# A Hymba-style layer on eight cores: attention tiles 0 to 2 moved behind the others, x transfers from the start, and new orders on every engine

## The chip, the cores and the metric

One Trainium2 chip, all eight cores. Each core computes one of eight batch elements, with the same program and the same weights, and the cores exchange nothing. The metric is the device time of the slowest core in microseconds.

## The reference

One layer, D = 1024, 2048 latent tokens and 256 context tokens per batch element:

```
hx = modulate(rmsnorm(x), sh_a, sc_a)          # shifts and scales from silu(c) @ w_ada
u  = hx @ w_in                                  # q,k,v,o of 4 mLSTM heads x 128; 16 gates; 8 query, 2 kv heads x 64
q_m, k_m = silu(dwconv3(u_qk))                  # convolution over tokens, width 3
h_m = mlstm_forward + mlstm_backward            # chunked scans, exponential input gate, start state from the context
y_m = h_m * rsqrt(mean(h_m^2) + eps) * gain * sigmoid(o)
y_a = softmax over {|i-j| <= 128, all context, sink} of rope(q) rope(k) times v
x  = x + g_a * ([y_m, y_a] @ w_out)
a, val = split(modulate(rmsnorm(x), sh_f, sc_f) @ w_up)      # 2 x 2816 columns
x  = x + g_f * ((gelu(dwconv3(a)) * val) @ w_down)
out = rmsnorm(x)
```

## The kernel before

Each core holds everything of its batch element in SBUF. Tokens are cut in 16 latent tiles and 2 context tiles of 128. There are 22 column groups of 128 for the up projection and 5 groups of 410 tokens for convolutions.

Five engines run five instruction streams. Each stream is written out by hand as a string: in PE_PLAN two characters are one operation and the PSUM bank it writes (eight banks of 512 F32), in ACT_PLAN, DVE_PLAN, POOL_PLAN and SP_PLAN one character is one stage. `taken` hands to each letter the next item of its list; `NO` numbers the items, and every wait counts a semaphore up to such a number. An engine executes its string strictly in order, so a stage that waits holds all behind it.

TensorE's letters, in the order in which they first appear: a and A (modulation, first from `wada`, then by quarters from `adst`), t (transposes of normalized x), k (attention k, v and gates), q (attention queries), c (convolution input), s (a 128x128 score slot for all eight heads), p (product with attention v of one tile, over its four or five slots), v, o, K and C (mLSTM v and o projections, key transpose, state product), r and R (gates of the residual spread over partitions), S, f, h, B, b (backward sweep over tiles 15 to 0: masked scores, forward and backward output, state, key transpose), O (out projection, two halves for a tile), T (second transposes), u and w (up projection, the convolved and the multiplied half), d (down projection).

Four stages follow each other. **Start:** GpSimd's queue loads, in this order, the first two sixths of w_ada as eight tiles `wada` (line 1273), `wkvg`, `wq` 4 and 5, `wqa`, `wq` 6 and 7, a first quarter `adst`; these transfers convert F32 to BF16. `wq` 0 to 3 follow at line 1299 after the modulation. SyncE loads x tiles at line 1458 into three buffers:

```python
if n == 1:
    w.wait_ge(d_ada1, 64)
if n > 3:
    w.wait_ge(a_xn, n - 3)
```

ScalarE squares and scales each tile (lines 778 and 783) into one of eight `xnb`, GpSimd computes the power between them, TensorE transposes, ScalarE and VectorE modulate into `hxT`. `rope` (line 1508) multiplies by tables `ropet` that come in four parts. **Middle:** convolutions, slots, v, o and the forward states, mixed. ScalarE takes the exponential of a slot into one of seven buffers `pT` (line 849), VectorE masks two of the five slots of a tile (line 1090) and divides the product (line 1106) into `yat`, and SyncE transposes that into `ya`. After the last v and o, `wout` is loaded in two halves (line 1360) and VectorE multiplies it by the gate (line 1111). **Sweep:** for each tile from 15 down, VectorE masks S into `sTm` (line 1165), f and h are summed into `hsum`, ScalarE squares into `hsq` (line 911), VectorE sums (line 1198), GpSimd adds the epsilon (line 1414) and takes the power (line 1417), ScalarE scales into `ytm` (line 919), SyncE transposes it into one of three `ymT` (line 1496), and O needs it. `sTm` 1 and `ymT` 1 and 2 lie where `pT` 5 and 6 lie; so the second S and the second `ymT` wait for the last attention product. **Up and down:** u and w of 22 column groups, d in four groups of column groups; the first 15 u use two buffers `fac`, the later ones four. At the end the final norm and the stores.

Of the kernel before, what the change touches and what calls it, by code (L numbers as in the profile page):

```python
# [13 lines left out]
D = 1024  # L14
# [11 lines left out]
ARENA = 207 * 1024  # L26
GW = 410
# [58 lines left out]
def kblocks(T):  # L86
# [10 lines left out]
SLOTS = [(T, kblk, mi) for T in range(NT) for kblk, mi in kblocks(T)]  # L97
# [16 lines left out]
    pv=range(NT),  # L114
# [27 lines left out]
def of(kind, pick=None):  # L142
# [24 lines left out]
    "Q": ("qkcw", [0]), "x": ("pow", of("x")), "k": ("kr", of("kvg", lambda i: i >= NCT)), "q": ("qr", of("qa")), "D": ("cout", of("conv", by_pool)), "1": ("ones", of("v")),  # L167
    "V": ("vw", of("st")), "s": ("dec", of("st")), "b": ("vwb", of("hb")), "f": ("vwf", of("hf")), "B": ("bdec", of("bst")),
    "y": ("og", of("hb")), "H": ("hp", of("hb")), "n": ("np", of("n")), "d": ("wdb", range(NCG)), "z": ("fp", of("fin")), "Z": ("fx", of("fin", by_act)),
# [3 lines left out]
    "x": ("x", of("x")), "r": ("rope", range(4)), "l": ("late", [0]), "k": ("kr", of("kvg")), "q": ("qr", of("qa")), "p": ("yat", of("pv")),  # L173
# [17 lines left out]
    "d7u2w6d7w6d7d2u6d7u2d7w6d7u2w3d7w3d2d3u7d6u3d6w7d2u6w3d2w3d2d6d3d2d6d3d2d6d3d2"
)
ACT_PLAN = (
    "xXxXxXtxkXktxxkXkcXxcCXCxxXXtxXxkxXkkXtxkxcXXxctXCcCcxckkxXxXCCkXksstsssCkkckckCkCgcckcgCCsgCsvssccCscCcssCcCsscCcCvsCcc"
    "sss0csCCCcs0cssvsCCscc0CsCcs0cssvsCcCc0CC0csosscC0ssCovscsCsssccos0CsCosscsoC0scssvsosc0sosssso0sssssCccCocsCC0vscCoscCs"
    "sCoc0ov0oC0ooosssrrvsssssssss0bbss0fbhbBfyBhfbhyBbfnyBhfbyBhnNfyNhbnBbfyBnTNhfNybnhnBbfyTBNuhfuNyUUbnBnhfTNyBhfbNbyBhfby"
    "BhfynnhTNuBfyNUBnhnfTyuhNuNUyuUUnnuTNNUnnuTuNNUUuuTUUuuUUuuUUuuUUuuUUuuUUuuUUuRURuUuUuuUUuuUUuuUUuUuUuUuUuUuUuUuuUUuuUUu"
    "uUUuuUUuuUUuuUUuuUUuuUUuUuuUUuUuUuuUUuUuUuUuUuUuUuUuuUUuuUUuuUUuuUUuuUUuuUUuuUUuUuuUUuUuUuUuUuUuUuUuUuUuUuuUUuuUUzuUzZzu"
    "uUzUZuzUzuZuUzUuUzZzuuUzUZuzUzzzzz"
)  # L200
DVE_PLAN = (
    "aatkktkkcCcDCqtttqqkkkqktqqcCctCtktcDqkccCCCqkqkDqOtttqkqmkqqkqckqcCkCkDcccCCgCDpDvmmKKcCcpCcDCcCmDcvCsmcKKcCsCDpcCcCvmm"
    "scKCDDsKpcAACcCmAmsDcKcCsCDKvpcAACcCmmAsKcDcsvCCpKDscAAComcCAKmDopcACDmmsccCCovKpAoAmmscCopKcCmmsoAcpCAomvKmsopDAmAmsccC"
    "CDKcDCocpCcoCKDmsDovsKrcrsCooKomKpmvoomspwmmSswpmwwSSwfwhBwHfpwBhfSHhBSHxfBxhfSHxBhSxHfSxxhxBHfTBxxxhfSHxxhBSHfTBxxhfSHu"
    "uUUxxBhfBSHhfGTBHShSBHfxxxhxxHfSThxxBHfSxuxUxBhfGTHGxhxuHUuUGuGUxxTRuGUxxGTuUuUGGTuuUUGGuUuGUuGUuGUuGUuGUuGUuGUuGUuGUuGU"
    "uGUuGUuGUuGUGuUuGUGuUudUddddddddddddddddGddddddGudUudUGudUGudUGudUGudUGudUGduGUduGUuGUuGUuGUuGUuGUuGUuGUuGUuGUuGUuGUuGUu"
    "GUuGUuGUuGUuGUGuUudUddddGddddddGddddudUdGddddudUdGudUuGUdudUGudUGudUGudUGudUGduGUduGUuGUuGUuGUuGUuGUuGUuGUuGUuGUuGUuGUuG"
    "UGuUudUdddGddddddGdddddudUGdddudUuGUdudUGudUGduGUduGUdudUGduGUduGUduGUdudUGuGUuGUuGUGuUudUdGdZuGUdGddduUZduGUdGudUGddZdu"
    "UduUGdZuGUdGddduUZduGUdGudUGddZdddZddZdddZZZ"
)  # L210
# [14 lines left out]
def build():  # L225
# [13 lines left out]
    rope_d = inp("rope", [128, NT, 2, 64])  # L239
    cst_d = inp("consts", [128, 4, 128])  # L240
    wada_d = inp("w_ada", [6, 128, KC, 1024])
    wqk_d = inp("w_qk", [8, 128, KC, 128])
    wkvg_d = inp("w_kvg", [128, KC, 272])
    wqa_d = inp("w_qa", [KC, 128, 512])
# [47 lines left out]
    nhalf = A("nhalf", [128, 4], F32)  # L292
    gainh = A("gainh", [128, 512], F32)
# [40 lines left out]
    ropet = at("ropet", [128, NT, 2, 64], F32, R0)  # L334
    wkvg = at("wkvg", [128, KC, 272], BF16, R1)
    wqa = at("wqa", [128, KC, 512], BF16, R2)
    xbuf = [at("xbuf%d" % i, [128, D], F32, R3 + 4096 * i) for i in range(3)]
# [30 lines left out]
    hsq = at("hsq", [128, 4, 128], F32, R4)  # L368
    ytm = at("ytm", [128, 512], BF16, R4 + 2048)
# [19 lines left out]
    def sems(names):  # L389
# [5 lines left out]
    d_rope = sems("d_rope0 d_rope1 d_rope2 d_rope3")  # L395
    d_x = sems("d_x0 d_x1 d_x2")
# [27 lines left out]
    g_vwb, g_vwf, g_bdec, g_og, g_hp, g_np, g_wdb, g_fp, g_fx = sems(  # L424
        "g_vwb g_vwf g_bdec g_og g_hp g_np g_wdb g_fp g_fx")


# [339 lines left out]
    def scalar(e):  # L767
# [3 lines left out]
        for stage, i in taken(ACT_PLAN, ACT_STAGES):  # L771
# [876 lines left out]
```

## Time and profile before

| | |
|---|---|
| median of 3 runs | 933.09 us (931.23 to 933.82) |
| the profiled execution, its time | 938.34 us |
| its span, slowest core (core 4) | 936.7 us |
| spans of the eight cores | 921.4 to 936.7 us |
| TensorE busy | 828.5 us |
| VectorE, ScalarE, GpSimd busy | 595.8, 470.4, 366.4 us |
| mean granted TensorE clock, core 4 | 0.958 |

The span runs from the first to the last instruction of the slowest core. Busy time of an engine is the union of its instructions. Where a row names a stretch as A:B, it is in microseconds from the start of the span. A transfer's time to landing is counted from its issue.

### The profile page before, as it was taken

The page shows a single profiled execution, that of the slowest core. Times are in us where ns is not written, and L with a number is a line of the kernel's source. Part 1 is how long each engine was busy: PE and PEld are TensorE (multiplying, and loading weights), DVE is VectorE, ACT ScalarE, POOL GpSimd, SP SyncE. Part 2 cuts the span into 40 slices and gives each one's busy share as a digit, 9 for nine tenths or more (in the row PEclk, how much of TensorE's full clock was granted, in tenths as well). Part 3 has the DMA queues.
Part 4 walks back from the last instruction along what each step waited for, and adds up shares of the span by engine and source line. Part 5 has one row for each costly group of instructions (what it writes and reads, how often), then busy time and mean ns, then how long its engine had stood idle before and what let it go on. Part 6 is the DMA issues. An engine that isn't in the chain of part 4 may idle for free.

```text
span 936.7 us, 17644 instructions; the slowest of 8 cores (921.4 to 936.7 us)
## 1 busy us (share of the span) xinstructions
PE 828.5 (88%) x5658; PEld 450.7 (48%) x5658; DVE 595.8 (64%) x1180; ACT 470.4 (50%) x826; POOL 366.4 (39%) x450
## 2 busy tenths in 40 slices
PE   0267998999999748789999999999999999999996
PEld 0135564545554435455555544555445554555442
DVE  0035686878758598779766555556656556666667
ACT  0457747676866747898783411233213331224553
POOL 4224575677335659787330430061000240001334
PEclk9987998999999969999999999999999999999998
DMA  9998657198760563323574211152101611000223
GB/s 139 210 211 172 152 74 114 22 116 100 84 59 7 79 127 89 87 63 108 115 123 85 45 23 24 23 91 45 23 0 24 110 25 23 1 1 12 90 113 157
DMA packets 67849, 74.22 MB, mean 79 GB/s; under 512 B 32176, under 2 KB 51632, under 8 KB 67760
## 3 DMA queue, kind: packets, MB, share of 16 engines
q0 software_dynamic: 29696, 37.79, 27.6%
q1 hardware_dynamic: 38064, 35.32, 14.9%
q8 instruction: 47, 0.77, 0.3%
q14 instruction: 42, 0.34, 0.1%
HBM read 95.60 MB, written 8.39 MB: 111 GB/s over the span
## 4 chain that ended last, share of the span: by engine, by line
PE 77%; DMA 9%; DVE 5%; issue 4%; ACT 3%; POOL 2%; SPq 1%; POOLq 0%; DVEq 0%; ACTq 0%
PE pp L538 53%; PE pp L735 16%; PE pp L616 2%; PE pp L629 2%; DMA wada<-w_ada 2%; DMA ropet<-rope 2%; DMA xbuf<-ctx 1%; DMA adst<-w_ada 1%; DMA xbuf<-x 1%; DMA x<-x 1%; DMA ymT<-ytm 1%; PE pp L571 1%; DVE sTm L1165 1%; ACT pT L849 1%; ACT xnb L783 1%
## 5 line engine op out<-in xcount | busy, mean ns | idle before, releaser
L538 PE MATMUL pp<-hxT,wub 128*128 128x410 bf16 (+3 forms) x1760 | 327.6, 344 | 1.4 <-ACT ktmb L887 1.0
L538 PEld LDWEIGHTS pp<-hxT,wub 128*128 128x128 bf16 x1760 | 173.4, 99 | 148.5 <-issue 8.6
L962 ACT ACTIVATE fac<-pp,ffcw 128x410 f32<-128x410 f32 (+1 forms) x110 | 75.8, 689 | 166.1 <-PE pp L538 164.7
L1231 DVE SCALAR_TENSOR_TENSOR fac<-pp,ffcw,fac 128x410 f32<-128x410 f32 (+2 forms) x110 | 70.7, 643 | 111.2 <-ACT fac L962 111.0
L969 ACT ACTIVATE fac<-fac 128x410 f32<-128x410 f32 (+1 forms) x110 | 59.5, 543 | 114.1 <-DVE fac L1242 113.9
L1262 DVE TENSOR_TENSOR x<-pp,x 128x512 f32<-128x512 f32 x128 | 87.7, 688 | 38.9 <-PE pp L735 37.7
L735 PE MATMUL pp<-wdb,qT 128*128 128x512 bf16 x384 | 104.8, 382 | 0.0
L1375 POOL DMA_DIRECT2D wub<-w_up x22 | 12.4, 564 | 201.7 <-PE pp L538 196.3
L735 PE MATMUL pp<-wdb,kT 128*128 128x512 bf16 x320 | 90.6, 381 | 0.0
L849 ACT ACTIVATE pT<-pp 128x1024 bf16<-128x1024 f32 x78 | 76.8, 1026 | 13.8 <-PE pp L616 13.1
L1242 DVE SCALAR_TENSOR_TENSOR fac<-pp,ffcw,fac 128x410 f32<-128x410 f32 (+1 forms) x110 | 69.9, 637 | 1.4
L538 PE MATMUL pp<-hxT,wq 128*128 128x414 bf16 (+2 forms) x320 | 62.5, 342 | 0.0
L735 PEld LDWEIGHTS pp<-wdb,qT 128*128 128x128 bf16 x384 | 37.7, 98 | 43.6 <-issue 2.6
L1429 POOL TENSOR_TENSOR wdb<-wdb,gfbc 128x1024 bf16<-128x1024 bf16 x22 | 46.5, 2139 | 19.3 <-ACT gfbc L949 10.1
L1383 POOL DMA_DIRECT2D wdb<-w_down x22 | 11.8, 562 | 95.5 <-PE pp L735 89.5
L735 PEld LDWEIGHTS pp<-wdb,kT 128*128 128x128 bf16 x320 | 31.2, 98 | 35.7 <-issue 3.4
L1255 DVE TENSOR_TENSOR qT<-fac,pp 128x410 bf16<-128x410 f32 (+1 forms) x60 | 34.6, 578 | 11.2 <-PE pp L538 7.2
L538 PEld LDWEIGHTS pp<-hxT,wq 128*128 128x128 bf16 x320 | 29.3, 98 | 25.2 <-issue 4.6
L538 PE MATMUL pp<-wout,ymT 128*128 128x512 bf16 x128 | 33.7, 387 | 8.1 <-ACT ktmb L887 1.9
L814 ACT ACTIVATE acc<-pp,qkcw 128x410 f32<-128x410 f32 (+2 forms) x44 | 29.6, 682 | 20.8 <-PE pp L538 20.1
L1255 DVE TENSOR_TENSOR kT<-fac,pp 128x410 bf16<-128x410 f32 (+1 forms) x50 | 29.0, 579 | 16.5 <-PE pp L538 11.1
L1066 DVE SCALAR_TENSOR_TENSOR acc<-pp,qkcw,acc 128x410 f32<-128x410 f32 (+3 forms) x44 | 27.2, 623 | 17.5 <-ACT acc L814 17.2
(190 smaller groups left out, 1392.0 us busy)
## 6 DMA issues: line engine op xcount, KB each, us to landing
wub<-w_up POOLq DMA_DIRECT2D x22, 512.0 KB, 5.3
adst<-w_ada POOLq DMA_DIRECT2D x16, 512.0 KB, 7.4
xbuf<-x SPq DMA_DIRECT2D x16, 512.0 KB, 8.8
x<-x SPq DMA_DIRECT2D x16, 512.0 KB, 3.8
out<-x SPq DMA_DIRECT2D x16, 512.0 KB, 2.6
wdb<-w_down POOLq DMA_DIRECT2D x22, 256.0 KB, 8.7
wada<-w_ada POOLq DMA_DIRECT2D x8, 512.0 KB, 18.0
wq<-w_qk POOLq DMA_DIRECT2D x8, 256.0 KB, 40.5
```

The costliest lines, as they stand in the source:

```text
L538: ins = e.matmul(ps1(b)[:, c0_:c0_ + n], lhs(k), rhs(k), start=(k == 0), stop=(k == KC - 1))
L735: ins = e.matmul(ps1(b), gT[c % 8][:, q_of(T)], wdb[c % 9][:, half * 512:(half + 1) * 512], start=(c == c0_), stop=(c == c1_ - 1))
L814: e.activation(acc[(n - 1) % 4][:, 0:o1 - o0], ps1(bank_of[("conv", i)])[:, o0 - i0:o1 - i0], AF.Identity, bias=qkcw[:, j, 3:4], scale=qkc ...
L849: e.activation(pT[pb][:].rearrange("p a c -> p (a c)"), ps2(bank_of[("slot", i)]), AF.Exp, scale=0.125).then_inc(a_exp, 1)
L962: e.activation(fac[f][:, 0:o1 - o0], ps1(bank_of[("upa", i)])[:, o0 - i0:o1 - i0], AF.Identity, bias=ffcw[:, c, 3:4], scale=ffcw[:, c, 1:2 ...
L969: e.activation(fac[f][:, 0:o1 - o0], fac[f][:, 0:o1 - o0], AF.Gelu_apprx_tanh).then_inc(a_gelu, 1)
L1066: e.scalar_tensor_tensor(ac[:, s:m], ps1(bank_of[("conv", i)])[:, o0 - i0 - 1 + s:o1 - i0 - 1], qkcw[:, j, 0:1], ac[:, s:m], ALU.mult, ALU ...
L1231: e.scalar_tensor_tensor(ac[:, s:m], ps1(bank_of[("upa", i)])[:, o0 - i0 - 1 + s:o1 - i0 - 1], ffcw[:, c, 0:1], ac[:, s:m], ALU.mult, ALU. ...
L1242: e.scalar_tensor_tensor(ac[:, 0:m], ps1(bank_of[("upa", i)])[:, o0 - i0 + 1:o0 - i0 + 1 + m], ffcw[:, c, 2:3], ac[:, 0:m], ALU.mult, ALU. ...
L1255: e.tensor_tensor(gT[c % 8][:, o0:o1], fac[fac_of(n)][:, 0:m], ps1(bank_of[("upv", i)])[:, 0:m], ALU.mult).then_inc(v_g, 1)
L1262: e.tensor_tensor(xs, ps1(bank_of[("down", i)]), xs, ALU.add).then_inc(v_down, 1)
L1429: e.tensor_tensor(wdb[i % 9][:], wdb[i % 9][:], gfbc[:], ALU.mult).then_inc(g_wdb, 1)
```

## The change

- The attention tiles come in the order 3 to 15, 0, 1, 2 (`ATT`), for slots and products. The last ones now stand between the first steps of the sweep. The second S and the second `ymT` wait for `high_pT`, the last product that reads `pT` 5 or 6, in place of all sixteen. `ya` of tile T is awaited by its place in the new order.
- x tiles have four buffers in place of three (the fourth where `Cst` lies), and the first no longer waits for `d_ada1`. `Cst` is zeroed after the last x is normalized, as a stage of GpSimd's order, and not at the start.
- The rope tables are one table of 16 row entries and one column entry (17 x 64 F32 per partition in place of 16 x 128) in one transfer; `rope` reads both with one strided access.
- w_ada from column 2048 on is laid out in quarters of 256 columns, contiguous per partition, and w_qa in two halves, contiguous per partition; the arrangement is made on the host as before for other weights.
- `hsq` has a 129th column per head that holds the epsilon; the sum takes it in, and GpSimd's add at line 1414 is gone.
- `ytm` has two buffers.
- All six order strings are new. In the new GpSimd order the first `adst` and `wq` 0 to 3 come after the x stages. In TensorE's, both a stand first, two c stand ahead of the first k, and u, w and d use all eight banks in looser succession.

```diff
-SLOTS = [(T, kblk, mi) for T in range(NT) for kblk, mi in kblocks(T)]
+ATT = list(range(3, NT)) + list(range(3))
+SLOTS = [(T, kblk, mi) for T in ATT for kblk, mi in kblocks(T)]
...
-    pv=range(NT),
+    pv=ATT,
...
+    high_pT = max(NO["pv"][SLOTS[n][0]] for n in pT_of if pT_of[n] >= 5)
...
 PE_PLAN = (
-    "a0t0t1a2k0k1t0t1k0k1c2c0q0t0t1t2t3q1q0k3k1k0q3k2t0t1q3q4k5q3q2c0c1c6t7k4t0t7t0c1c7q0q5k4k1s6q3q2s0t4s6t5t0t1s4s6k0q1q3k2"
...
+    "a0a0t1t0t2t3c2c3k1k0t4t5k6t7t5k7k4q6t2t5k0k6q1q2c1q7q2q5c3k1q7q2c4t6c5t3t1k4t0c3c1k0k7k2k6q4q5k0q4t5t7t2t6q7q6k2k4q0q7q6"
...
 # tensor
-                w.wait_ge(d_yat[T % 2], 16 * (T // 2 + 1))
+                w.wait_ge(d_yat[(NO["pv"][T] - 1) % 2], 16 * ((NO["pv"][T] - 1) // 2 + 1))
...
 # scalar: y
-                if n > 1:
-                    w.wait_ge(d_ymT[(n - 2) % 3], 16 * ((n - 2) // 3 + 1))
+                if n == 2:
+                    w.wait_ge(v_og, NT)
+                if n > 2:
+                    w.wait_ge(d_ymT[(n - 3) % 3], 16 * ((n - 3) // 3 + 1))
...
 # vector: S
                 if n == 2:
-                    w.wait_ge(p_pv, NT)
+                    w.wait_ge(p_pv, high_pT)
...
 # gpsimd
-        e.dma_start(out=wqa[:], in_=wqa_d.rearrange("k p n -> p k n")).then_inc(d_wqa, 16)
+        e.dma_start(out=wqa[:].rearrange("p (a k) n -> p a k n", a=2), in_=wqa_d.rearrange("a p k n -> p a k n")).then_inc(d_wqa, 16)
...
-        e.memset(Cst[:], 0.0).then_inc(g_sets, 1)
...
+            elif stage == "cst":
+                w.wait_ge(a_xn, NTT)
+                e.memset(Cst[:], 0.0).then_inc(g_sets, 1)
...
-                e.dma_start(out=adst[i % 2][:], in_=wada_d[q][:, :, qu * 256:(qu + 1) * 256]).then_inc(d_adst[i % 2], 16)
+                e.dma_start(out=adst[i % 2][:], in_=wadar_d[q - 2][qu]).then_inc(d_adst[i % 2], 16)
...
+            elif stage == "eps":
+                w.wait_ge(v_cout, len(cv_dve))
+                w.wait_ge(g_cout, len(cv_pool))
+                e.memset(hsq[:, :, 128:129], EPS).then_inc(g_eps, 1)
...
-                e.tensor_scalar(fsm[:, fi, 3, :], fsm[:, fi, 2, :], EPS, None, ALU.add).then_inc(g_own, 1)
-                own += 1
-                w.wait_ge(g_own, own)
-                e.tensor_tensor(fsm[:, fi, 3, :], fsm[:, fi, 3, :], nhalf[:], ALU.pow).then_inc(g_hp, 1)
+                e.tensor_tensor(fsm[:, fi, 3, :], fsm[:, fi, 2, :], nhalf[:], ALU.pow).then_inc(g_hp, 1)
...
 # sync
-                if n == 1:
-                    w.wait_ge(d_ada1, 64)
-                if n > 3:
-                    w.wait_ge(a_xn, n - 3)
-                e.dma_start(out=xbuf[(n - 1) % 3][:], in_=ctx_v[i] if i < NCT else x_v[i - NCT]).then_inc(d_x[(n - 1) % 3], 16)
+                if n > NXB:
+                    w.wait_ge(a_xn, n - NXB)
+                e.dma_start(out=xbuf[(n - 1) % NXB][:], in_=ctx_v[i] if i < NCT else x_v[i - NCT]).then_inc(d_x[(n - 1) % NXB], 16)
...
-                w.wait_ge(a_xn, 3 * i + 1)
-                e.dma_start(out=ropet[:, 4 * i:4 * i + 4, :, :], in_=rope_d[:, 4 * i:4 * i + 4, :, :]).then_inc(d_rope[i], 16)
+                e.dma_start(out=ropet[:], in_=rope_d).then_inc(d_rope, 16)
...
                 if n == 2:
-                    w.wait_ge(p_pv, NT)
+                    w.wait_ge(p_pv, high_pT)
```

## Rows read from the trace of the kernel before

**Rows 1.** The page's first part: busy us, share of the span, instructions.
```profile
PE 828.5 (88%) x5658; PEld 450.7 (48%) x5658; DVE 595.8 (64%) x1180; ACT 470.4 (50%) x826; POOL 366.4 (39%) x450
```
**Rows 2.** Busy time by stage; second column is the stretch's length.
```profile
core 4: us, PE busy (x) PEld busy (x) DVE busy (x) ACT busy (x) POOL busy (x), PEclk, DMA share, GB/s
0.00:42.00 42.00, 5.12 (x140) 5.10 (x141) 1.26 (x6) 7.24 (x10) 12.80 (x31) 1.00 0.96 175
42.00:80.00 38.00, 20.38 (x119) 12.58 (x116) 13.00 (x43) 23.50 (x39) 12.33 (x24) 0.79 1.12 204
80.00:150.00 70.00, 64.73 (x447) 38.80 (x446) 49.32 (x145) 45.09 (x84) 40.87 (x55) 0.94 0.63 117
150.00:311.00 161.00, 155.25 (x1469) 82.32 (x1469) 120.42 (x216) 113.00 (x162) 92.06 (x99) 0.98 0.58 68
311.00:353.00 42.00, 24.25 (x305) 16.94 (x302) 32.46 (x65) 25.37 (x45) 26.93 (x31) 0.81 0.65 117
353.00:450.00 97.00, 81.52 (x667) 48.25 (x666) 80.06 (x214) 81.59 (x190) 75.39 (x95) 0.99 0.33 90
...
500.00:900.00 400.00, 400.00 (x2098) 206.20 (x2097) 240.58 (x393) 121.41 (x204) 73.61 (x66) 0.98 0.20 40
```
**Rows 3.** Waits of TensorE: total us, times, longest.
```profile
PE pp L571 <- ACT xnb L783: 24.9, 4, 16.4
...
PE pp L691 <- DVE sTm L1165: 3.0, 1, 3.0
...
PE pp L558 <- DMA adst<-w_ada: 1.0, 1, 1.0
```
**Rows 4.** Timeline of the start, and the instructions of tile wada.
```profile
20.37 13.97 SPq L1458 DMA_DIRECT2D xbuf<-x  x4
...
45.60 3.79 PE L538 MATMUL pp<-wkvg,hxT 128*128 128x272 bf16 x16 [3.33 <-ACT hxT L796]
...
L1273 POOL DMA_DIRECT2D wada<-w_ada x8: 536/563/774, 1.6 to 5.5; - x8
...
DMA to landing us min/median/max: 8.7/18.0/31.0
```
**Rows 5.** Two stretches of the start, columns as in rows 2.
```profile
4.00:20.00 16.00, 0.00 (x0) 0.00 (x0) 1.09 (x5) 0.88 (x2) 7.96 (x17) 1.00 1.03 152
22.00:36.00 14.00, 0.28 (x11) 0.20 (x8) 0.17 (x1) 3.21 (x4) 0.79 (x2) 1.00 1.02 213
```
**Rows 6.** Groups of TensorE in 150:311: count | busy us, mean ns | idle before.
```profile
L538 PE MATMUL pp<-wv,hxT 128*128 128x512 bf16 x120 | 29.9, 395 | 0.3 <-DVE ktm L1118 0.3
L616 PE MATMUL pp<-ya,kaT 64*128 64x512 bf16 x118 | 20.9, 387 | 2.0 <-DVE Cst L1130 1.0 <-ACT pT L849 0.6 <-DVE acc L1077 0.4
L629 PE MATMUL pp<-va,pT 128*128 128x65 bf16 x440 | 15.7, 196 | 0.6 <-DVE modfm L1011 0.5
```
**Rows 7.** Groups of VectorE in 311:353, columns as in rows 6.
```profile
L1111 DVE TENSOR_TENSOR wout<-wout,gabc 128x1024 bf16<-128x1024 bf16 x8 | 9.9, 1252 | 1.8 <-DMA wout<-w_out 1.8
L1165 DVE TENSOR_TENSOR sTm<-pp,cstf 128x1024 bf16<-128x1024 f32 x4 | 4.8, 1217 | 0.0
L1090 DVE TENSOR_TENSOR pT<-pT,mneg 128x1024 bf16<-128x1024 bf16 x5 | 4.0, 813 | 0.3 <-ACT pT L849 0.2
L1106 DVE TENSOR_TENSOR yat<-pp,pvd 128x512 bf16<-128x512 f32 x4 | 2.8, 692 | 0.6 <-DVE pvd L1100 0.3
```
**Rows 8.** Timeline of GpSimd at the first sum of squares: start, length.
```profile
344.86 0.23 POOL L1414 TENSOR_SCALAR fsm<-fsm 128x4 f32<-128x4 f32 x1
345.24 1.05 POOL L1417 TENSOR_TENSOR fsm<-fsm,nhalf 128x4 f32<-128x4 f32 x1
```
**Rows 9.** The page's transfers: count, KB each, median us to landing.
```profile
wub<-w_up POOLq DMA_DIRECT2D x22, 512.0 KB, 5.3
adst<-w_ada POOLq DMA_DIRECT2D x16, 512.0 KB, 7.4
...
wkvg<-w_kvg POOLq DMA_DIRECT2D x1, 544.0 KB, 35.6
```

More of the change, by code:

```diff
@@ L172 @@
 SP_STAGES = {
-    "x": ("x", of("x")), "r": ("rope", range(4)), "l": ("late", [0]), "k": ("kr", of("kvg")), "q": ("qr", of("qa")), "p": ("yat", of("pv")),
+    "x": ("x", of("x")), "r": ("rope", [0]), "l": ("late", [0]), "k": ("kr", of("kvg")), "q": ("qr", of("qa")), "p": ("yat", of("pv")),
     "1": ("x1", of("n")), "y": ("ym", of("hb")), "F": ("fn", [0]), "Z": ("out", of("fin"))}
 PE_PLAN = (
-    "a0t0t1a2k0k1t0t1k0k1c2c0q0t0t1t2t3q1q0k3k1k0q3k2t0t1q3q4k5q3q2c0c1c6t7k4t0t7t0c1c7q0q5k4k1s6q3q2s0t4s6t5t0t1s4s6k0q1q3k2"
@@ L333, in build @@
     wada = [[at("wada%d_%d" % (q, i), [128, 2, 1024], BF16, (blk(12 + i) if q == 0 else QK_AT + 16384 + 4096 * i)) for i in range(4)] for q in range(2)]
-    ropet = at("ropet", [128, NT, 2, 64], F32, R0)
+    ropet = at("ropet", [128, NT + 1, 64], F32, R0)
     wkvg = at("wkvg", [128, KC, 272], BF16, R1)
     wqa = at("wqa", [128, KC, 512], BF16, R2)
-    xbuf = [at("xbuf%d" % i, [128, D], F32, R3 + 4096 * i) for i in range(3)]
+    xbuf = [at("xbuf%d" % i, [128, D], F32, R3 + 4096 * i if i < 3 else CST_AT) for i in range(NXB)]
     xnb = [at("xnb%d" % i, [128, D], BF16, blk(i)) for i in range(8)]
@@ L367, in build @@
     xn3 = [at("xn3_%d" % i, [128, D], BF16, R3 + 2048 * i) for i in range(2)]
-    hsq = at("hsq", [128, 4, 128], F32, R4)
-    ytm = at("ytm", [128, 512], BF16, R4 + 2048)
+    hsq = at("hsq", [128, 4, 129], F32, R4)
+    ytm = [at("ytm%d" % i, [128, 512], BF16, a) for i, a in enumerate((R4 + 2080, GAIN_AT))]
     ktmb = [at("ktmb%d" % i, [128, 4, 128], BF16, HXC_AT + 1024 * i) for i in range(2)]
@@ L918, in scalar @@
                 for h in range(4):
[L919 removed]
+                    ins = e.activation(ytm[(n - 1) % 2][:, h * 128:(h + 1) * 128], hsum[(n - 1) % 2][:, h, :], AF.Copy, scale=fsm[:, (n - 1) % 4, 3, h:h + 1])
                 ins.then_inc(a_y, 1)
@@ L1495, in sync @@
                 w.wait_ge(a_y, n)
-                e.dma_start_transpose(out=ymT[(n - 1) % 3][:], in_=ytm[:]).then_inc(d_ymT[(n - 1) % 3], 16)
+                e.dma_start_transpose(out=ymT[(n - 1) % 3][:], in_=ytm[(n - 1) % 2][:]).then_inc(d_ymT[(n - 1) % 3], 16)
             elif stage == "fn":
@@ L1562, in _rope_table @@
     inv = 10000.0 ** (-np.arange(16, dtype=np.float64) / 16)
-    tab = np.zeros((L, 2, 64), np.float64)
-    for d in range(64):
-        axis, half, p = d // 32, (d % 32) // 16, d % 16
-        ang = (row if axis == 0 else col) * inv[p]
-        tab[:, 0, d] = np.cos(ang)
-        tab[:, 1, d] = -np.sin(ang) if half == 0 else np.sin(ang)
-    return np.ascontiguousarray(tab.reshape(NT, 128, 2, 64).transpose(1, 0, 2, 3)).astype(np.float32)
+    tab = np.zeros((128, NT + 1, 4, 16), np.float64)
+    for t in range(NT + 1):
+        ang = (row.reshape(NT, 128)[t] if t < NT else col[:128])[:, None] * inv
+        tab[:, t, 0], tab[:, t, 1], tab[:, t, 2], tab[:, t, 3] = np.cos(ang), np.cos(ang), -np.sin(ang), np.sin(ang)
+    return np.ascontiguousarray(tab.reshape(128, NT + 1, 64)).astype(np.float32)
 def _consts():
@@ L1616, in host_maps @@
         "consts": _consts(),
-        "w_ada": _blocks(f(w_ada)[0], 1024),
+        "w_ada": _blocks(f(w_ada)[0][:, :2 * D], 1024),
+        "w_adar": _blocks(f(w_ada)[0][:, 2 * D:], 256).reshape(4, 4, 128, KC, 256),
         "w_qk": _blocks(win[:, :1024], 128),
         "w_kvg": _kp(win[:, _KVG]),
-        "w_qa": np.ascontiguousarray(win[:, _QH]).reshape(KC, 128, 512),
+        "w_qa": np.ascontiguousarray(win[:, _QH].reshape(2, 4, 128, 512).transpose(0, 2, 1, 3)),
         "w_v": np.ascontiguousarray(win[:, 1024:1536]).reshape(KC, 128, 512),
```

108 lines of the change are left out of this document (55 added, 53 removed).

## The prediction

> **What bounds the kernel now.** I read the page's first part, then busy time by stage, then the waits of TensorE, then the start and the two places where TensorE is not full. TensorE is busy 828.5 of 936.7 us, far ahead of VectorE with 595.8 [rows 1]; the 108 us in which it idles are what orders and transfers can win. The stages say where they lie [rows 2]: 36.9 us in 0:42, 17.6 in 42:80, 5.3 in 80:150, 5.8 in 150:311, 17.8 in 311:353 and 15.5 in 353:450; nearly all of the rest is the last stores. From 500 to 900 us it is never idle. The waits of TensorE [rows 3] name normalized rows (24.9 us, 4 waits), the sweep's first masked score tile (3.0) and the streamed weight quarters (1.0).
>
> The profiled execution took 938.3 us, 1.6 over its span and 5.2 over the median of 933.1. I sum differences against 938.3 and take them off 933.1 unchanged.
>
> **The start.** SyncE sends the first x tile only when the first four modulation tiles have landed, at 20.37; the eighth, issued last at 5.5, landed 31.0 us later, so at 36.5; TensorE, which has two blocks of transposes in front of it, does its first projection at 45.60 [rows 4]. The change lets four x tiles go at about 3.4. What they hide: by the time the modulation exists, the first eight tiles are normalized rather than three. What they cost: with almost nothing but GpSimd's queue the core took in 152 GB/s, with both 213 [rows 5]. Eight modulation tiles and eight x tiles of 512 KB are 8.4 MB, 39 us at 213 GB/s, so the modulation lands near 43 instead of 36.5, and the first modulated columns are there near 48, 2.4 us later than now.
>
> The Trainium skill ("DMA: Bandwidth & Descriptors", Queues, rings and completion order) says that each DMA engine takes turns between the queues that have work, and this rule speaks against sending x early. By equal turns the modulation gets half of the 213 GB/s, and its 4.2 MB land near 43, as in the estimate above; with x behind it in one line it would be 36.5.
>
> Next in GpSimd's queue stand wkvg and two wq tiles. wkvg, issued right behind at 6.0, landed 35.6 us later [rows 9], at 41.6, 5.1 us after the modulation for 544 KB. At that pace two wq tiles (512 KB) take 5 us more and wqa (1 MB) 10: wkvg 48, wq 53, wqa 63, the last two wq 68. The new order puts two convolution pieces, which need the wq tiles, ahead of the first k/v/gate projection, so TensorE waits until 53, and then has transposes and five such projections ready until wqa is in. TensorE's 20.4 us of work in 42:80 [rows 2], less two blocks of eight transposes done beforehand (1.9), is 18.5: the state of 80 us is reached near 72. I take 7 of these 8 us, since the order will not be free of stalls. Bounds: a loss of 4 (x tiles 9 to 12 and the rope table, 2.6 MB, go ahead of the weights at 213 GB/s, 12 us) and a gain of 11 (both modulation and weights as now). The four wq tiles and the first weight quarter that are now sent in or before this stretch move behind the x tiles; what covers their absence is the later convolutions and quarters, first needed after 150 us. If that cover fails, it is the 10 us of one load, once. The single rope table (544 instead of 1,024 KB) follows the ninth x tile and lands ahead of 53; VectorE waited for the old one inside the same stretch. The changed access in `rope` has the same elements and form: 0. The memset of Cst moves behind all x work: 1.2 us of a GpSimd with room.
>
> **Attention tiles.** The order of tiles changes to 3 to 15, then 0 to 2. Counted in the two orders, 64 score slots and 12 products stood ahead of the last o projection, now 55 and 10. In 150:311 TensorE is 96% busy [rows 2]; 59 slots cost 20.9 us and 11 products 15.7 [rows 6], so 9 slots are 3.2 us and 2 products 2.9. Against that the last v projection, key transpose and state product now stand ahead of the last o projection: eight matmuls of 0.25 [rows 6] and eight short ones, some 0.1 each by their group, 2.8 us. That stretch gets 3.3 us shorter. Slots and products are added between the last o projection and the first out projection, 311:353, where TensorE has 17.8 us free and takes them for nothing. But there VectorE is the bound: 32.5 of 42 us, and from 325 on nearly without a gap, with eight wout scalings of 1.25, masks of 0.81 and attention outputs of 0.69 [rows 7]. In the new order of VectorE this stretch has four more masks (3.2) and two more outputs with their reciprocals (2.4), and one masked S (1.2), one sum of squares (0.7) and one state sum (0.7) fewer: 3.0 more, against 9.5 us of idle in its early part. I let the idle take it: 0. ScalarE has nine more exponentials, 9 us on 25.4 of 42: it fits. The S, the sum and the last attention output come later instead, 3 us of VectorE among 17 us of idle in 353:450; I take 1 us. Sum: -3.3 + 0 + 1 = -2.3. Bounds: +2 (nothing of the 3.0 absorbed, nor of the 3 that come later) and -9 (TensorE's idle in 311:353 halves, from 17.8 to 8.9).
>
> The finer waits: the second S now waits for the last tile that uses the two late pT buffers instead of all of them, as does the second ym transpose. Behind S stood VectorE's queue, but TensorE's 3.0 us wait for sTm came while VectorE was busy with wout: I take 0, bounds 0 and -3. ym and yat transposes share SyncE's queue: tiles 14 to 16 in the order now stand behind the first y transposes; they are needed last, and what hides them is thirteen out projections.
>
> **Epsilon column and second ytm.** Per step GpSimd loses one add: the pow starts 0.38 us after it [rows 8], 16 times, 6.1 us in all on an engine that is 78% busy in 353:450. It lies on the path from the sum to ym only in steps in which nothing else is late. The reduce reads 516 instead of 512 elements. ScalarE waited for the single ytm 0.5 us in all. I take -1, bounds 0 and -5.
>
> **Weight layouts.** A quarter of w_ada now comes in rows of 8 KB, as w_up does: 512 KB land in 7.4 us the one way and 5.3 the other [rows 9]. TensorE waited 1.0 us in all for quarters [rows 3]: I take -1, bounds 0 and -3.
>
> **The long tail of up and down.** 400 us with no idle TensorE, against 240.6 us of VectorE: a new order can win nothing there, and I take 0. The order is looser: several up products in a row, then their values, over eight banks instead of mostly three.
>
> The sum: -7 -2.3 -1 -1 = -11.3. That is 927.0 for the profiled execution and 921.8 for the median; I say **922**.
>
> **Rivals.** (1) The start gives its gain back: x transfers hold up modulation and wq by 7 us more than I reckon, and the convolution pieces, which need a later weight than wkvg, stand in front in TensorE's order. For it: the DMA share is over 1 up to 80 us [rows 2], so bytes moved ahead push others back. Against: 1.5 MB leave the stretch. Then -4.3: 929. (2) The change does nothing measurable: the start gives its gain back and VectorE, full in 325:353, passes on the moved masks and outputs (3.0), which cancels the 3.3. Then -1 to -2: 932. (3) Slower: the up/down order. Each gate product is followed on its bank by an operation as little as 1.2 us of TensorE's work later, and VectorE must by then have done a product behind whatever its own new order puts first, up to a run of a dozen adds. VectorE has 160 us idle in those 400 [rows 2], which speaks against it, yet the stage is the only one with no slack of TensorE's own: it decides once 13 us of idle appear in 400, 3%, or 0.12 us on each of the 110 pairs. At 0.2 us on each it is 22, so 942.
>
> **How the numbers follow.** Both gains about as reckoned (912 to 926): 0.50. Rival 1 (926 to 930): 0.22. Rival 2 (930 to 936): 0.10. Rival 3 (over 936): 0.18. 0.3% is 2.8 us, about what a measurement of this kernel can tell from no change. Faster takes the first two cases, 0.72; the same 0.09; slower 0.19. The range is 909 to 936: it leaves out rival 3 alone and takes in the low bounds of the start and the attention term; the likeliest case's own range is 912 to 926.
>
> **What would show it.** The modulation tiles' latest landing between 40 and 46 us; TensorE's second stretch of work begins near 53 with a convolution product; its idle time from 42 to 150 falls from 23 to 15 or 16. Twenty-three exponentials between the last o and the first out projection instead of fourteen, that gap 40 to 44 us, VectorE over 80% busy in it. GpSimd's add at the epsilon gone, quarters landing in about 5.3 us. No idle of TensorE in the 400 us before the tail. Wrong it is if idle shows up there, or if TensorE is still idle at 60 us.

## The result and the profile after

The kernel after takes 930.5 us (median of 19), the kernel before 933.1: a ratio of 0.9968 with a 95% interval of 0.9955 to 0.9981, by this ratio 3.0 us faster. On another chip it was 0.9949 (0.9922 to 0.9976). The forecast was 11 us, down to 922. Some executions of either kernel run slower, at a lower granted clock on the cores of one or both dies, and while medians are over all executions, ratios, intervals and the means over timed executions leave these out.

The slowest core's page and its stages, columns as in [rows 1] and [rows 2]:

```profile
PE 817.7 (88%) x5658; PEld 445.6 (48%) x5658; DVE 590.0 (63%) x1180; ACT 466.2 (50%) x826; POOL 359.1 (39%) x435
```

```profile
0.00:42.00 42.00, 2.69 (x96) 2.66 (x97) 1.05 (x6) 10.14 (x14) 11.84 (x29) 1.00 0.97 186
42.00:80.00 38.00, 26.47 (x213) 17.16 (x210) 12.39 (x47) 24.36 (x43) 8.20 (x18) 0.87 0.74 172
80.00:150.00 70.00, 64.45 (x426) 37.36 (x425) 54.49 (x149) 41.23 (x80) 50.70 (x68) 1.00 0.65 122
150.00:311.00 161.00, 148.59 (x1473) 80.49 (x1471) 116.48 (x210) 111.50 (x162) 89.39 (x107) 0.98 0.47 73
311.00:353.00 42.00, 27.22 (x294) 16.57 (x294) 36.49 (x75) 27.31 (x50) 21.87 (x20) 0.80 0.30 68
353.00:450.00 97.00, 84.71 (x656) 49.61 (x657) 76.72 (x205) 79.91 (x184) 69.35 (x81) 0.93 0.43 101
500.00:900.00 400.00, 399.73 (x2137) 208.01 (x2135) 238.72 (x403) 126.37 (x215) 75.70 (x71) 1.00 0.19 38
```

TensorE idles 17.1 us between 42 and 150 (22.9 before). The start itself: what SyncE issued, then TensorE.

```profile
3.41 3.41 SPq L1466 DMA_DIRECT2D xbuf<-x  x4
```

```profile
41.16 1.84 PE L554 MATMUL pp<-sc,wada 128*128 128x2 bf16 x64 [17.55 <-DMA wada<-w_ada]
42.87 3.57 PE L575 MATMUL pp<-identb,xnb 128*128 128x128 bf16 x32
50.11 2.64 PE L542 MATMUL pp<-hxT,wq 128*128 128x412 bf16 x8 [3.67 <-DMA wq<-w_qk]
53.72 2.91 PE L542 MATMUL pp<-hxT,wq 128*128 128x412 bf16 x8 [0.97 <-DMA wq<-w_qk]
56.42 2.42 PE L542 MATMUL pp<-wkvg,hxT 128*128 128x272 bf16 x16
```

The modulation is there at 41, four x tiles having been sent at 3.4; the first convolution product stands ahead of the first k/v/gate projection, and the wait for normalized rows that stood at 16.4 [rows 3] is now one for weights.

One core of one execution is a poor scale for 3 us: this core ended its output projections at 468.1, the other seven between 455.5 and 460.7, and the first profile of the kernel before was granted 0.99 of the clock in up and down, where its second profile and both of the kernel after have 1.00. So I compare means over the eight cores, and two profiles of each kernel (marks in us, each the start of a matmul; "again" are e5 and e9 below):

| | last attention projection | last o | first out | last out | last matmul | end |
|---|---|---|---|---|---|---|
| before | 132.6 | 309.9 | 352.6 | 471.7 | 920.9 | 930.5 |
| before again | 131.6 | 308.0 | 351.3 | 470.5 | 915.2 | 924.9 |
| after | 125.4 | 299.5 | 339.4 | 459.5 | 908.4 | 920.9 |
| after again | 124.8 | 298.8 | 338.9 | 458.2 | 907.0 | 919.5 |

Averaged over the two, the last output projection comes 12.3 us earlier: 7.0 in the start, 2.8 on to the last o, 3.0 in the gap between the last o and the first output projection, -0.5 in the sweep. Then 4.2 us are given back in up and down (444.7 before, at the full clock; 448.9 after) and 2.9 behind the last matmul (9.6; 12.5). The kernel's time goes by the slowest core, some 7 us above the mean in both kernels.

Both losses have rows. In the last 60 us of the kernel after TensorE waits for VectorE three times, 3.1 us, where "before again" shows no wait:

```profile
PE pp L739 <- DVE x L1269: 1.5, 1, 1.5
PE pp L739 <- DVE kT L1262: 1.3, 1, 1.3
PE pp L542 <- DVE x L1269: 0.3, 1, 0.3
```

The other is the closing DRAIN of GpSimd, an instruction with which each engine ends the program. Instructions of the closing line of kernel.py: engine, duration in ns (least, median, greatest), start. The kernel before, then the kernel after:

```profile
L1539 POOLq DRAIN  x1: 5816/5816/5816, 930.7 to 930.7; - x1
L1539 DVEq DRAIN  x1: 1299/1299/1299, 932.2 to 932.2; - x1
L1539 SPq DRAIN  x1: 7/7/7, 936.2 to 936.2; - x1
```

```profile
L1546 POOLq DRAIN  x1: 8672/8672/8672, 922.0 to 922.0; - x1
L1546 DVEq DRAIN  x1: 1297/1297/1297, 923.6 to 923.6; - x1
L1546 SPq DRAIN  x1: 7/7/7, 927.6 to 927.6; - x1
```

SyncE's starts when the last store has landed. Before, GpSimd's ended 0.3 us after that; now it ends 3.1 us after it, at 930.7, and so does the program. The list of waits puts this wait down to TensorE's queue ("SPq L1546 <- PEq L1546: 3.3"), whose own DRAIN was over at 918.8; the durations say whose it was.

### The profile page after: what moved, and what is told of

Read it like the earlier page. It is cut to its first block, busy times and chain, and to the rows that moved or that the text cites. A ratio compares the mean times of both kernels' runs of the same rounds, so it can differ in the third digit from the quotient of the medians.

```text
span 930.9 us, 17547 instructions; the slowest of 8 cores (916.7 to 930.9 us)
## 1 busy us (share of the span) xinstructions
PE 817.7 (88%) x5658; PEld 445.6 (48%) x5658; DVE 590.0 (63%) x1180; ACT 466.2 (50%) x826; POOL 359.1 (39%) x435
## 3 DMA queue, kind: packets, MB, share of 16 engines
q0 software_dynamic: 14592, 37.79, 24.9%
## 4 chain that ended last, share of the span: by engine, by line
PE 66%; DMA 12%; DVE 7%; issue 6%; POOL 4%; ACT 4%; SPq 1%; DVEq 0%; POOLq 0%; ACTq 0%
PE pp L542 43%; PE pp L739 16%; DMA xbuf<-x 4%; DMA ya<-qrb 2%; PE pp L620 2%; DMA xbuf<-ctx 1%; DMA kaT<-krb 1%; PE pp L633 1%; DMA wout<-w_out 1%; DMA x<-x 1%; ACT pT L853 1%; POOL cth L1342 1%; DMA ymT<-ytm 1%; POOL qrb L1333 1%; PE pp L712 1%
## 5 line engine op out<-in xcount | busy, mean ns | idle before, releaser
L542 PE MATMUL pp<-hxT,wub 128*128 128x410 bf16 (+3 forms) x1760 | 315.2, 337 | 0.5 <-DVE x L1269 0.3
L542 PEld LDWEIGHTS pp<-hxT,wub 128*128 128x128 bf16 x1760 | 170.5, 98 | 139.1 <-issue 6.3
L1238 DVE SCALAR_TENSOR_TENSOR fac<-pp,ffcw,fac 128x410 f32<-128x410 f32 (+2 forms) x110 | 68.4, 639 | 28.1 <-ACT fac L968 28.1
L542 PE MATMUL pp<-hxT,wq 128*128 128x414 bf16 (+2 forms) x320 | 65.1, 352 | 10.4 <-DVE v L1141 5.3
L1249 DVE SCALAR_TENSOR_TENSOR fac<-pp,ffcw,fac 128x410 f32<-128x410 f32 (+1 forms) x110 | 66.6, 636 | 0.9
L542 PE MATMUL pp<-wout,ymT 128*128 128x512 bf16 x128 | 36.9, 415 | 5.2 <-DMA ymT<-ytm 4.4
L620 PE MATMUL pp<-ya,kaT 64*128 64x512 bf16 x156 | 28.1, 407 | 12.0 <-DVE Cst L1136 4.6
L554 PE MATMUL pp<-sc,wada 128*128 128x2 bf16 x128 | 3.7, 165 | 39.3 <-DMA wada<-w_ada 39.3
## 6 DMA issues: line engine op xcount, KB each, us to landing
wq<-w_qk POOLq DMA_DIRECT2D x8, 256.0 KB, 27.6
```

The costliest lines, as they stand in the source:

```text
L542: ins = e.matmul(ps1(b)[:, c0_:c0_ + n], lhs(k), rhs(k), start=(k == 0), stop=(k == KC - 1))
L620: ins = e.matmul(ps2(b)[:, hk * 512:(hk + 1) * 512], kaT[64 * hk:64 * hk + 64, kblk * 128:(kblk + 1) * 128], ya[T][64 * hk:64 * hk + 64, : ...
L1238: e.scalar_tensor_tensor(ac[:, s:m], ps1(bank_of[("upa", i)])[:, o0 - i0 - 1 + s:o1 - i0 - 1], ffcw[:, c, 0:1], ac[:, s:m], ALU.mult, ALU. ...
L1249: e.scalar_tensor_tensor(ac[:, 0:m], ps1(bank_of[("upa", i)])[:, o0 - i0 + 1:o0 - i0 + 1 + m], ffcw[:, c, 2:3], ac[:, 0:m], ALU.mult, ALU. ...
```

## The experiments

The last column of this table is the mean span of the eight cores over the timed executions, less that of the kernel before in the same session. For the kernel after it is -4.1 (e9). Each of these differences has a standard error of 0.3 to 0.5, and e5, the kernel before against itself, came out at +0.3; where two of them are subtracted, below, 1 us is about what can be told from nothing.

| | median us | ratio to before (95%) | cores' mean |
|---|---|---|---|
| e1 | 929.8 | 0.9978 (0.9954 to 1.0002) | -2.7 |
| e2 | 934.5 | 1.0024 (0.9999 to 1.0050) | +3.7 |
| e3 | 933.1 | 1.0008 (0.9983 to 1.0034) | +0.2 |
| e4 | 946.6 | 1.0147 (1.0096 to 1.0198) | +17.0 |
| e5 | 931.6 | 1.0009 (0.9974 to 1.0043) | +0.3 |
| e6 | 924.9 | 0.9934 (0.9908 to 0.9960) | -7.4 |
| e7 | 936.5 | 1.0045 (1.0022 to 1.0068) | +1.4 |
| e8 | 934.0 | 1.0010 (0.9985 to 1.0035) | +1.6 |
| e9 | 927.3 | 0.9949 (0.9922 to 0.9976) | -4.1 |
| e10 | 922.9 | 0.9898 (0.9849 to 0.9946) | -8.7 |
| e11 | 924.4 | 0.9937 (0.9918 to 0.9957) | -7.6 |
| e12 | 931.8 | 0.9990 (0.9958 to 1.0022) | -0.7 |
| e13 | 947.6 | 1.0133 (1.0116 to 1.0150) | +13.9 |
| e14 | 933.9 | 0.9996 (0.9980 to 1.0012) | -1.0 |
| e15 | 934.5 | 0.9982 (0.9966 to 0.9998) | -0.5 |

**Orders joined (e1 to e4).** A first guess was that the new order of up and down eats the gain.

```diff
 # e1: the kernel after; e2: the kernel before, with the roles exchanged
 # PE_PLAN, ACT_PLAN, DVE_PLAN, POOL_PLAN, from up unit 98 and down product 96 on
-<the kernel's own order>
+<the other kernel's order>
```

> The changed kernel, in which the last part (up products from number 99, down products from 97, their VectorE and ScalarE stages and the final norm) runs in the order of the kernel before. Theory: the changed kernel reaches its last up product some 7 to 8 us earlier at equal clock and gives back 6 from there to the end, because late adds and gate products of VectorE stop TensorE and the stores bunch. Then the stretch from the last up product to the end falls from 26 to 20 us, and the time to about 5 to 6 us under the changed kernel, 924 to 926. Rival: the longer end comes from the start or the sweep (x tiles or weights late), whatever the last order: then no change, 930 to 931.

> The kernel before, in which only that last part runs in the order of the changed kernel. Theory: 5 to 6 us slower than the kernel before, 938 to 939, with 26 us from the last up product to the end. Rival (the end is longer for another reason): within 1 us of the kernel before, 933.

e2 is 3.7 us slower by the cores' mean: from the last output projection to the last matmul it takes 448.2 in place of 444.7, with the same three waits of TensorE (1.5, 1.3 and 0.3) in its last group. So the new last group costs some 3.5 us. e1 seemed to deny it, but TensorE idles 3.4 us in 800:850, at the join: where the orders were cut they had not issued the same work, and the join stalled for as much as the old last group saves.

```diff
 # e3: the kernel after, from up unit 15 on in the order of before
 # e4: the kernel after up to conv unit 12 and the last q projection, then the order of before, tiles 0 to 15
-ATT = list(range(3, NT)) + list(range(3))
+ATT = list(range(NT))
```

(The edit of `ATT` is in e4 alone.)

> The changed kernel with the whole up and down stage (up products from number 16 on, all down products, the final norm) in the order of the kernel before. Theory: the same as with the last group alone, 924 to 926, since TensorE was never idle in 500 to 900 us in either kernel. Rival: the rest of the stage costs or wins too; then it differs from the last group alone by more than 1.5 us.

> All host layouts, buffers and the epsilon column of the changed kernel and its order up to the twelfth convolution piece and the last attention projection; from there the order of the kernel before, with attention tiles in their old order. Theory: the start is worth 5 to 7 us, so 926 to 928, with the first v projection some 10 us earlier than now or less, as slots that stood among the projections now follow them. Rival: the earlier start is lost before the out projections, 931 to 933.

e3 has at most 0.2 us of idle in its last group but 5.4 at its own join, in 480:500. e4 reached the last attention projection at 125.4, exactly as the kernel after, and then idled 27.6 us up to the last o (11.6 in the kernel after, 9.8 before). Both orders are written for a state of all five engines, and a piece of one behind a piece of the other meets another state. These two measure the join, and neither theory is decided by them.

**The end (e5 to e8, e15).**

```diff
 # e6 on the kernel after, e15 on the kernel before; e5 is the kernel before unchanged
             elif stage == "fp":
                 n = NO["fin"][i]
+                if n == 1:
+                    e.drain()
```

> The kernel before, unchanged, run a second time so that its profile at an ordinary clock and its cores' spans stand beside those of the kernel after. Theory: the first profiled execution of the kernel before (938.3) was dearer than its median because of the clock granted from 500 us on; here up and down should show a granted clock near 1.00, the last output projection should end within 3 us of 471 (mean of the eight cores), GpSimd's last DRAIN should take 5.8 us, and the time should be within 0.3% of the kernel before. Rival: the first profile was ordinary and the median came from something else; then the clock from 500 us on is again 0.99 or less and the profiled time again 4 us above the median.

> The kernel after, with one DRAIN more on GpSimd, ahead of its first step of the final norm, where it waits some 15 us for ScalarE. In the kernel after GpSimd's last DRAIN takes 8.67 us and ends last of all (5.82 in the kernel before, the same on every core). Theory A: that time is bookkeeping of the transfers that GpSimd issued and can be done once, early: the new DRAIN takes some 8 us in the idle stretch, the last one under 2, SyncE's own end sets the end, and the time falls by 2.9 (927.5, ratio to the kernel before 0.994). Theory B: every DRAIN costs its 8.67 whatever stood before it: the last one stays at 8.67 and the time stays at 930.5.

> The kernel before with the early DRAIN of GpSimd. In its profile GpSimd's DRAIN ended at 936.55 and SyncE's own began at 936.2, so they were 0.3 apart. Theory A: only those 0.2 to 0.5 us are gained, the time is within 0.1% of the kernel before, and the 3 us that the early DRAIN gave the kernel after were the layout's. Theory B: the gain is 3 us here too (0.997), and then it is not the layout's descriptors that made the end dearer.

e5 shows the clock at 1.00 and 444.7 us from last output projection to last matmul, so the first profile's up and down were dear by clock. In e6 the new DRAIN (first row) starts beside a 2.1 us multiplication and ends inside the 15 us wait of GpSimd that follows, and the last one (second row) takes 1.45 to 1.46 us on all eight cores:

```profile
L1443 POOLq DRAIN  x1: 9449/9449/9449, 842.6 to 842.6; - x1
```

```profile
L1548 POOLq DRAIN  x1: 1456/1456/1456, 917.1 to 917.1; - x1
...
L1548 SPq DRAIN  x1: 7/7/7, 922.7 to 922.7; - x1
```

The program now ends with the last store, 9.4 us behind the last matmul, and the cores' mean is 3.3 us below that of the kernel after. In the kernel before the same edit (e15) is worth 0.5: there the two ends were nearly at a tie already.

```diff
 # e7: the kernel after with this undone; e8: the kernel before with this alone
-e.dma_start(out=adst[i % 2][:], in_=wada_d[q][:, :, qu * 256:(qu + 1) * 256])
+e.dma_start(out=adst[i % 2][:], in_=wadar_d[q - 2][qu])
```

> The kernel after, with the modulation's 16 quarters read from the old weight array again (rows of 1 KB in place of 8 KB). Theory A: GpSimd's last DRAIN grows with how few or how many descriptors its transfers left; with the old layout it is back at 5.82, the end is 2.9 earlier, and the slower quarters (issue 0.94 in place of 0.59 us, landing 7.4 in place of 5.5) cost 1 at most: 928 to 929. Theory B: the DRAIN depends on something else that changed (the number of semaphores, the rope table, the fourth buffer): it stays at 8.67 and the time is 931 to 932.

> The kernel before, with the quarters in the new layout alone. Theory A (as in the run with the quarters of old in the kernel after): GpSimd's last DRAIN is 8.67, the closing barrier ends 2.9 later than before, and the quarters' faster issue gives back at most 1: 933 to 935, so 0.2% to 0.3% slower than the kernel before. Theory B: the DRAIN stays at 5.82 and the time is that of the kernel before less at most 1 (931 to 932). The prediction gave the layouts -1.

The layout of the quarters sets the DRAIN. The kernel after with the old layout, and the kernel before with the new one:

```profile
L1545 POOLq DRAIN  x1: 5814/5814/5814, 929.1 to 929.1; - x1
```

```profile
L1540 POOLq DRAIN  x1: 8674/8674/8674, 933.2 to 933.2; - x1
```

The surprise of e7 is its time. With 2.9 us less at the end it should be faster, and its cores' mean is 5.5 above the kernel after: from the last attention projection to the last o it takes 181.9 in place of 174.1, and 5.9 of this difference are idle time of TensorE. Each quarter costs GpSimd's queue 0.94 in place of 0.59 us and lands later, as the transfers of the kernel after and of e7 say:

```profile
adst<-w_adar POOLq DMA_DIRECT2D x16, 512.0 KB, 5.5
```

```profile
adst<-w_ada POOLq DMA_DIRECT2D x16, 512.0 KB, 8.6
```

So with the new orders the layout is worth 8.4 ahead of the closing DRAIN (5.5 + 2.9), and with the old ones about 1.3 (e8: +1.6 with a DRAIN 2.9 longer). Which of the two, issue or landing, makes the new order late was not tried apart.

**A version that beats both (e9 to e11).** The two orders can be cut where both have issued the same work on every engine; there are such places. (In e1 TensorE's order was cut five w and one d short of the other's, and these were put in at the join.)

```diff
 # e10: kernel after, early DRAIN, and all orders of before from up unit 28 on
 # e11: the same from up unit 78 on, behind the second round of down; e9: kernel after unchanged
-<new order>
+<order of before>
```

> The kernel after, unchanged, on the chip of the next three runs, so that they are compared with it and not only with the kernel before. Theory: 930 to 931 (ratio to the kernel before 0.997 to 0.998); mean span of the eight cores 921, last output projection at 459.5, last matmul at 908.5, end 12.2 later. A rival to 'the front's gain is real' would be that the first profile was lucky: then the last output projection ends at 463 or later.

> The kernel after with the early DRAIN of GpSimd, and from the 28th unit of the up projection on all orders of the kernel before, joined where both orders have issued the same work on each engine. Theory A (the new up/down order costs what the start gave): TensorE's idle time from 700 us on falls from 3.3 to 0.3 (means over the cores), last output projection to last matmul falls from 449 to 445, and the time is 3.5 under the kernel after with the early DRAIN: 921 (ratio to the kernel before 0.989). Theory B (the earlier front makes up and down dearer whatever their order, as two joins of orders with 450 and 453 between the same marks suggested): it stays at 448 to 450 and the time is 924 to 926. Point of care: the join itself may stall; then the idle time stands at the join, near 510 us, and not after 850.

> The same with the join at the 78th unit of the up projection, so that the first two rounds of down keep the new order and the last two have the old one. Theory A puts all of the loss in the last group (0.28 + 1.31 + 1.48 on one core): 921 to 922 as well. If the new order also costs in its middle (busy time of up and down 445.5 for 444.7), this one is 0.8 slower than the join at the 28th unit. Theory B: 924 to 926.

e10 takes 922.9 us, 1.0% under the kernel before, and 3.3 of its 4.6 us under the kernel after (cores' mean) are the early DRAIN's, as in e6. Idle time of TensorE from 700 us on is 0.2, as before the change, and the last output projection and last matmul lie 446.4 apart. TensorE's waits from 470 us on, on the slowest core of e10 (all at the join) and of e9:

```profile
PE pp L542 <- DVE fac L1249: 1.2, 2, 0.9
```

```profile
PE pp L739 <- DVE x L1269: 1.5, 1, 1.5
PE pp L739 <- DVE kT L1262: 1.3, 1, 1.3
PE pp L542 <- DVE fac L1249: 0.3, 1, 0.3
PE pp L542 <- DVE x L1269: 0.3, 1, 0.3
```

e11 has none in the last group either, but one of 2.1 at its join, and loses with it most of what it wins over e6. Between the last output projection and the last matmul TensorE is busy 444.3 us before (e5), 445.1 after and 444.9 in e10, and idle 0.4, 3.8 and 1.5: of the 4.2 lost, 3.4 are idle time. Theory A holds in these marks, with 2.4 us won back, as the join takes 1.2. In time e10 is 1.3 under e6 by the cores' mean, and the intervals of the two overlap.

**Parts of the front (e12 to e14).**

```diff
 # e12: the kernel after
             if stage == "x":
                 n = NO["x"][i]
+                if n == 1:
+                    w.wait_ge(d_ada1, 64)
```

> The kernel after with one wait more: SyncE's first transfer of x waits again for the modulation's second matrix. Theory A (the prediction's: what the start gains is the transfer order): the first convolution is back from 49.7 to 54 to 56, the last attention projection from 125.4 to 130 or more, and the time is 4 to 6 above the kernel after: 934 to 936. Theory B (the start's gain is that of the new order of TensorE's queue and would be there without the early transfers): the first convolution moves to 54 but the last attention projection stays within 2 us of 125.4, and the time within 2 us of the kernel after. What is late by the wait is taken up by the idle time that TensorE has between 50 and 125 anyway.

Between the two: the first convolution product is at 54.0 (49.7), the last attention projection at 128.4 (125.4 and 124.8), the cores' mean 3.4 above that of the kernel after. The early transfers are half of the start's 7.0; the rest came with the new orders, buffers and layouts, and was not split further. Where the early x pays is in TensorE's waits from 0 to 130 on core 0 of e12, and of the kernel after:

```profile
PE pp L554 <- DMA wada<-w_ada: 34.3, 2, 19.8
PE pp L575 <- ACT xnb L787: 13.9, 3, 5.1
PE pp L542 <- ACT hxT L800: 3.3, 1, 3.3
```

```profile
PE pp L554 <- DMA wada<-w_ada: 39.3, 2, 22.2
PE pp L575 <- ACT xnb L787: 4.2, 1, 4.2
PE pp L542 <- DMA wq<-w_qk: 4.0, 1, 4.0
...
PE pp L542 <- ACT hxT L800: 0.6, 1, 0.6
```

The modulation comes 5.0 us later with x beside it and 4.0 of waiting for weights appear, but 9.7 us of waiting for normalized rows go, and 2.7 of what follows on them.

```diff
 # e13: the kernel after; between the first sweep step and the last attention tile
-PE_PLAN  ...b3C6p0s4s2s4s6B2s0s4S6b7p2S7f0h4s6s6s2f0S6p4...
+PE_PLAN  ...C6p0s4s2s4s6s0s4p2s6s6s2p4...b3B2S6b7S7f0h4f0S6...
 # likewise in ACT_PLAN, DVE_PLAN and SP_PLAN: attention work first, sweep work behind it
```

> The kernel after with its orders rearranged in one stretch only: on TensorE, ScalarE, VectorE and SyncE, what belongs to the last attention tiles and the projections beside them is issued ahead of every sweep step, output projection and first new row that the new order puts between them. Theory A (the prediction's: the tiles beside the sweep steps save a few us of a VectorE-bound gap at most): the first output projection comes 2 to 4 us later than in the kernel after and the time is 929 to 931 against 927 to 930 for the kernel after (about 2.3 lost). Theory B (the tiles beside the sweep are what made the gap shrink, and more): the first output projection and the last one come 8 or more us later, the time is 936 or more. Theory C: all of the gain of that stretch came from the transfers and the layout; the time stays within 1 us of the kernel after.

Theory B. The gap between the last o and the first output projection is 56.0 us (40.0), and the cores' mean is 18.0 above that of the kernel after. That is far more than the 3.0 by which the gap differs between the kernels. So e13 shows that this order needs the tiles among the sweep steps, not what moving them was worth against the order of before, which was written for tiles in sequence; that was not tried apart.

```diff
 # e14: the kernel after; and the sum over hsq[:, :, 0:128]
-e.tensor_tensor(fsm[:, fi, 3, :], fsm[:, fi, 2, :], nhalf[:], ALU.pow).then_inc(g_hp, 1)
+e.tensor_scalar(fsm[:, fi, 3, :], fsm[:, fi, 2, :], EPS, None, ALU.add).then_inc(g_own, 1)
+own += 1
+w.wait_ge(g_own, own)
+e.tensor_tensor(fsm[:, fi, 3, :], fsm[:, fi, 3, :], nhalf[:], ALU.pow).then_inc(g_hp, 1)
```

> The kernel after with GpSimd again adding epsilon in an instruction of its own ahead of the power, and VectorE's sum over 128 columns, not 129. It undoes the epsilon column alone; the second transposing buffer stays. Theory A (the prediction's, 1 us for both): the sweep is 0 to 1 us longer and the time the same as that of the kernel after within 1 us. Rival: GpSimd's extra instruction and its wait on itself, 16 times 0.5 to 0.7 us, lie in the chain from the sum to the scaled row: the sweep is 4 or more us longer.

The rival holds. The sweep takes 124.5 us (119.7), and the cores' mean is 3.1 above that of the kernel after (on another chip; each is taken against the kernel before on its own): sixteen additions in that chain are worth 3 to 5 us.

The finer waits were not tried apart. In the new order of TensorE the second sweep step stands ahead of the last products, so a wait for all products would wait for itself: waits and order are one edit.

## Why the prediction was wrong

**The start: right in size, its cause shown for half.** -7 forecast, -7.0 measured. The modulation landed at 41.1 (43 forecast), wkvg at 47.7 (48), wqa at 62.9 (63), the first convolution product began at 50.1 (53), and TensorE's idle time in 42:150 fell to 17.1 (15 or 16). But with x late again (e12) only 3.0 to 3.5 of the 7.0 go, where the early x was the main argument. The rest came with orders, buffers and layouts and was not split, so the exact match may be in part luck. The Trainium skill ("DMA: Bandwidth & Descriptors", Queues, rings and completion order) says that the DMA engines take turns between queues. By that rule the modulation was to land near 43 (an estimate), by one line at 36.5, and the 41.1 of the trace is nearer to turns. In e12, where x starts at 19.8, about as before the change, the modulation landed at 36.2.

**Attention tiles: right in direction, short in one term.** The stretch to the last o got 2.8 shorter (3.3 forecast). TensorE's work in it fell by 4.1 (e5 against the mean of both profiles of the kernel after), but its idle time rose by 1.7, and with the old layout of the quarters (e7) the stretch is 181.9, some 5 longer than before. So the work moved as forecast, and the layout, priced elsewhere at 1, is what kept the gain. The gap got 3.0 shorter, where I forecast 0, as VectorE, which I took for its bound, was to fit 3.0 us more of work into its idle time: 22 exponentials stand in it on the slowest core (23 forecast) and VectorE is busy 33.2 of 41.2 us, near enough to the signals, yet TensorE's idle time in the gap fell from 17.2 to 13.4 (mean of the cores), so VectorE did not bound it as I took it to. What does was not tried. The sweep gave back 0.5 of all this.

**Epsilon column and layouts: each -1, and worth more.** Undone in the new orders, they cost 3.1 and 8.4. They can't be added up: x late (3.4), tiles ahead (18.0), epsilon (3.1) and quarters (8.4) make 33 where the whole front, up to the last output projection, won 12.3. Each edit was priced against the waits of the order that did not use it. That the sum of the front, -11.3, came within a microsecond is luck: such errors met.

**The long tail of up and down: the step that failed.** I took 0 since TensorE has no idle there in 500:900. What the new order cost is 4.2 us, 3.4 of it idle, nearly all in the last group: three waits for VectorE (1.5, 1.3 and 0.3) between 5 and 16 us ahead of the last matmul. On the slowest core they lie behind 900, which my stages did not hold, and 500:900 has 0.3 us of idle as before; on the others they lie partly ahead of it, and the mean idle time in 500:900 is 2.4 us (0.3 before), the sign of being wrong that I had named. My third rival had the mechanism, an up or down product behind a late VectorE, but asked 13 us of it. (Its 22 us on top of the sum make 944, not 942.)

**The end: a term that was missing.** The sum stopped at the last matmul. The new layout lengthens GpSimd's closing DRAIN from 5.8 to 8.7 us, and all 2.9 of it is on the path (e7, e8). The trace of the kernel before had this DRAIN ending last, with the last store 0.3 us ahead of it: nothing there could hide a longer one. I had looked at no row behind the last matmul.

-12.3 + 4.2 + 2.9 is -5.2 by the profiles; over the timed executions on the other chip the cores' mean moved by -4.1, and by the ratios the slowest core moved by -3.0 and, on that chip, -4.7. This last microsecond or two is not explained. My first rival's 929 came near the number with a mechanism that did not occur.

## What to carry to other kernels

Follow the forecast to the last instruction of every engine, its closing DRAIN too: here the engine that issued the converting transfers ended last, and one DRAIN more in its idle stretch took that off the path. Price a part in the order that will use it: an edit that saves 1 us under the old order carried 8 under the new one. And when two orders are joined in an experiment, cut where both have issued the same work on each engine, or the join is what is measured.

## What the runs showed of the hardware

GpSimd's closing DRAIN is the same to 7 ns on all eight cores of a run, and hangs on what its queue has sent: 5.82 us with 29,696 packets (and 5.81 with 28,928), 8.67 with 14,592 (and with 15,360), 1.46 after an early one that took 9.4 itself. Fewer packets made it longer; why was not found. The Trainium skill ("VectorE: DVE Perf Modes", The DRAIN you can't avoid) gives some 12 ns, on all five engines, for the DRAINs of the runtime's preamble and postamble. The ones measured here stand at the closing line of kernel.py, and whether they are of that kind no run shows: SyncE's took 7 ns, or 13 in one run, VectorE's 1.3 us, TensorE's 2.0 and GpSimd's up to 8.7.
